# Five matmuls in place of six per weight tile in a float32 decoder trunk

### What is the reference?

```python
z = h @ w_in                                   # q, k, v, indexer, gates, convolution, merge gates
y_att  = (attn * silu(zga)) @ w_attn_out
y_conv = (silu(d) * silu(zgc)) @ w_conv_out
g_att, g_conv = split(sigmoid(zmerge))
out = (g_att * y_att + g_conv * y_conv) @ w_out
x = x + gate * out
```

### What was edited?

An accumulator's 544 tokens are now split into 250 and 294. In PSUM the first 250 end a bank and the other 294 begin the next, so both lie side by side. In merge and output groups one matmul streams the high and the low part of the first 250 tokens as 500 columns against the high weights; their products lie in two separate pieces of 250 columns of the bank, and VectorE adds them later, after scaling each. Input groups keep six matmuls, of 250 and 294 columns, in another order. The gates' load for the convolution branch waits for the merge of the group before, since the gates' buffer now also holds products.

```diff
-        def accv(m):
-            return acc[:, 2 * m:2 * m + 2, 0:HALF]
+        def accv(m, rows_=slice(0, P)):
+            return acc[rows_, 2 * m:2 * m + 2, :].rearrange("p a n -> p (a n)")[:, 512 - TWICE:512 - TWICE + TOK]
+        def early(m):
+            return acc[:, 2 * m, 512 - TWICE:512]
+        def early_hi(m):
+            return acc[:, 2 * m, 512 - 2 * TWICE:512 - TWICE]
+        def early_both(m):
+            return acc[:, 2 * m, 512 - 2 * TWICE:512]
+        def late(m):
+            return acc[:, 2 * m + 1, 0:TOK - TWICE]
...
-                    for x, (w, r) in enumerate(((w_hi_t, x_hi), (w_hi_t, x_lo), (w_lo_t, x_hi))):
-                        for h in range(2):
-                            last = pe.matmul(acc[:, 2 * m + h, 0:HALF], w[:, c % 2, k, P * m:P * m + P], r[:, kt, h * HALF:(h + 1) * HALF],
-                                             start=first and k == 0 and x == 0, stop=last_i and k == 3 and x == 2)
+                    hi, lo = (w[:, c % 2, k, P * m:P * m + P] for w in (w_hi_t, w_lo_t))
+                    opens, closes = first and k == 0, last_i and k == 3
+                    if n >= N_MG:
+                        pe.matmul(early_both(m), hi, x[:, :, kt, 0:TWICE], start=opens, stop=False)
+                    else:
+                        pe.matmul(early(m), hi, x[:, 0, kt, 0:TWICE], start=opens, stop=False)
+                    pe.matmul(late(m), hi, x[:, 0, kt, TWICE:TOK], start=opens, stop=False)
+                    if n < N_MG:
+                        pe.matmul(early(m), hi, x[:, 1, kt, 0:TWICE], start=False, stop=False)
+                    pe.matmul(early(m), lo, x[:, 0, kt, 0:TWICE], start=False, stop=closes)
+                    pe.matmul(late(m), hi, x[:, 1, kt, TWICE:TOK], start=False, stop=False)
+                    last = pe.matmul(late(m), lo, x[:, 0, kt, TWICE:TOK], start=False, stop=closes)
...
             def merge_conv(l, c, m):
-                dve.tensor_tensor(pair(tmp[:, m, :]), accv(m), pair(gates[:, m, :]), ALU.mult).then_inc(acc_free[m], 1)
+                st.then(dve.tensor_tensor(tmp[:, m, :], accv(m), gates[:, m, :], ALU.mult))
+                st.wait()
+                dve.tensor_tensor(gates[:, m, first], early_hi(m), gates[:, m, first], ALU.mult).then_inc(acc_free[m], 1)
+                st.wait()
+                dve.wait_ge(acc_free[m], acc_set(l, n) + 1)
+                st.then(dve.tensor_tensor(tmp[:, m, first], tmp[:, m, first], gates[:, m, first], ALU.add))
...
             def new_x(l, c, m):
-                st.then(dve.scalar_tensor_tensor(out=pair(x_v[:, k, :]), in0=accv(m), scalar=g[:, 0:1], in1=pair(old), op0=ALU.mult, op1=ALU.add))
+                st.then(dve.scalar_tensor_tensor(out=x_v[:, k, :], in0=accv(m), scalar=g[:, 0:1], in1=old, op0=ALU.mult, op1=ALU.add))
+                st.wait()
+                st.then(dve.scalar_tensor_tensor(out=x_v[:, k, 0:TWICE], in0=early_hi(m), scalar=g[:, 0:1], in1=x_v[:, k, 0:TWICE], op0=ALU.mult, op1=ALU.add))
...
             def load_gates(l, c, conv_half):
                 if c == 0:
                     sp.wait_ge(S.k_turned, 32 * l + 32)
-                elif conv_half:
-                    sp.wait_ge(S.acc1_free, acc_set(l, N_MG + c - 1, 0) + 1)
                 else:
                     sp.wait_ge(S.merged, 16 * l + 2 * c)
```

More of the change, by code:

```diff
@@ L18 @@
 HALF = TOK // 2
+TWICE = 250
 KT = DM // P
@@ L375, in at @@
                 return area.enter_context(nc.sbuf_tensor(name, shape, dt))
-        act_hi = at(0, "act_hi", [P, KT, TOK], F32R)
+        act_both = at(0, "act", [P, 2, KT, TOK], F32R)
+        act_hi, act_lo = act_both[:, 0], act_both[:, 1]
         x_v = at(0, "x_v", [P, KT, TOK])
-        act_lo = at(8704, "act_lo", [P, KT, TOK], F32R)
         raw = at(17408, "raw", [P, 4, 4, 256])
@@ L464, in trunk_kernel @@
         yc = at(C + 11072, "yc", [P, CT_, TOK])
-        m_hi = at(C, "m_hi", [P, KT, TOK], F32R)
-        m_lo = at(C + 8704, "m_lo", [P, KT, TOK], F32R)
+        m_both = at(C, "merged", [P, 2, KT, TOK], F32R)
+        m_hi, m_lo = m_both[:, 0], m_both[:, 1]
         gates = at(C + 17408, "gates", [P, 4, TOK])
@@ L679, in load_x_old @@
             def load_x_old(l, c):
-                if c == 0:
-                    sp.wait_ge(S.acc1_free, acc_set(l, N_OUT - 1, 0) + 1)
-                elif c == 1:
+                if c < 2:
                     sp.wait_ge(S.merged, 16 * l + 16)
@@ L804, in aside @@
                     load_gates(l, 0, False)
-                if 0 <= c < 7 and i == 2:
-                    load_gates(l, c + 1, True)
                 if 1 <= c < 8 and i == 0:
+                    load_gates(l, c, True)
                     load_gates(l, c, False)
-                if n == N_OUT - 1 and i == 2:
-                    load_x_old(l, 0)
                 c = n - N_OUT
                 if c == 0 and i == 0:
+                    load_x_old(l, 0)
                     load_x_old(l, 1)
@@ L921, in evict @@
                     if n == N_KI:
-                        act.activation(pair(wi_new[:, :]), acc[ID:ID + IH, 0:2, 0:HALF], ACT.Copy, scale=IH ** -0.5 * ID ** -0.5).then_inc(acc_free[1], 1)
+                        act.activation(wi_new[:, :], accv(0, slice(ID, ID + IH)), ACT.Copy, scale=IH ** -0.5 * ID ** -0.5).then_inc(acc_free[1], 1)
                     if n > 0:
@@ L927, in evict @@
                     if gain is None:
-                        act.activation(pair(stage[:, m, :]), accv(m), ACT.Copy).then_inc(acc_free[m], 1)
+                        act.activation(stage[:, m, :], accv(m), ACT.Copy).then_inc(acc_free[m], 1)
                     else:
-                        act.activation(pair(stage[:, m, :]), accv(m), ACT.Copy, scale=par[:, l, gain:gain + 1])
-                        act.activation(pair(stage[:, 2 + m, :]), accv(m), ACT.Square).then_inc(acc_free[m], 1)
+                        act.activation(stage[:, m, :], accv(m), ACT.Copy, scale=par[:, l, gain:gain + 1])
+                        act.activation(stage[:, 2 + m, :], accv(m), ACT.Square).then_inc(acc_free[m], 1)
                 elif n < N_MA:
@@ L937, in evict @@
                         need(act, S.u_done, 8 * l + c - 1)
-                        act.activation(pair(gate[:, c % 2, :]), accv(0), ACT.Sigmoid).then_inc(acc_free[0], 1)
+                        act.activation(gate[:, c % 2, :], accv(0), ACT.Sigmoid).then_inc(acc_free[0], 1)
                 elif n < N_MG:
@@ L963, in evict @@
                         func = ACT.Sigmoid
-                    act.activation(pair(gate[:, place, :]), accv(m), func).then_inc(acc_free[m], 1)
+                    act.activation(gate[:, place, :], accv(m), func).then_inc(acc_free[m], 1)
                 elif n < N_OUT:
@@ L989, in deviation @@
                 act.wait_ge(S.ssq_ps, l + 1)
-                act.activation(pair(rstd[:, :]), accv(0), ACT.Sqrt, scale=1.0 / DM, bias=eps[:, :]).then_inc(S.rstd_x, 1)
+                act.activation(rstd[:, :], accv(0), ACT.Sqrt, scale=1.0 / DM, bias=eps[:, :]).then_inc(S.rstd_x, 1)
             def layer_input(l, tiles):
@@ L1191, in half_chunk @@
                     need(pe, acc_free[m], acc_set(l, n, part))
-                x_hi, x_lo = (m_hi, m_lo) if n >= N_OUT else (act_hi, act_lo)
+                x = m_both if n >= N_OUT else act_both
                 for k in range(4):
@@ L1217, in sum_squares @@
                     pe.wait_ge(S.acc0_free, acc_set(l - 1, NG - 1) + 1)
-                for h in range(2):
-                    pe.matmul(acc[:, h, 0:HALF], ones, ssq[:, h * HALF:(h + 1) * HALF], start=True, stop=False)
+                pe.matmul(early(0), ones, ssq[:, 0:TWICE], start=True, stop=False)
+                pe.matmul(late(0), ones, ssq[:, TWICE:TOK], start=True, stop=False)
                 pe.wait_ge(S.sq_ready, 16 * l + 16)
-                for h in range(2):
-                    last = pe.matmul(acc[:, h, 0:HALF], ones, sq[:, h * HALF:(h + 1) * HALF], start=False, stop=True)
-                last.then_inc(S.ssq_ps, 1)
+                pe.matmul(early(0), ones, sq[:, 0:TWICE], start=False, stop=True)
+                pe.matmul(late(0), ones, sq[:, TWICE:TOK], start=False, stop=True).then_inc(S.ssq_ps, 1)
             def ada(d):
@@ L1723, in make_u @@
                 sig, u = gate[:, s, :], conv[:, c + 1, :]
-                st.then(dve.tensor_tensor(u[:, HIST:HIST + HALF], acc[:, 2, 0:HALF], sig[:, 0:HALF], ALU.mult))
-                st.then(dve.tensor_tensor(u[:, HIST + HALF:HIST + SEQ], acc[:, 3, 0:SEQ - HALF], sig[:, HALF:SEQ], ALU.mult))
-                dve.tensor_tensor(u_s[:, s, :], acc[:, 3, SEQ - HALF:HALF], sig[:, SEQ:TOK], ALU.mult).then_inc(S.acc1_free, 1)
+                st.then(dve.tensor_tensor(u[:, HIST:HIST + SEQ], accv(1)[:, 0:SEQ], sig[:, 0:SEQ], ALU.mult))
+                dve.tensor_tensor(u_s[:, s, :], accv(1)[:, SEQ:TOK], sig[:, SEQ:TOK], ALU.mult).then_inc(S.acc1_free, 1)
                 st.then(dve.memset(u[:, 0:HIST], 0.0))
@@ L2033, in merge_conv @@
```

(19 more changed lines are left out.)

### Where does the old version spend its time?

The page is one execution under the profiler, slowest core; times in us unless marked ns, Lnnn a source line. Parts: engine busy times, 40 slices in busy tenths (PEclk is TensorE's granted clock), DMA queues, the critical chain, the costliest instruction groups (busy, mean ns, idle before and its releaser), DMA issues. The chain is left out here.

```text
span 3389.7 us, 66031 instructions
## 1 busy us (share of the span) xinstructions
PE 3305.2 (98%) x26750; PEld 3081.6 (91%) x26750; DVE 1900.9 (56%) x2535; ACT 1007.2 (30%) x1380; POOL 1228.7 (36%) x508
## 2 busy tenths in 40 slices
PE   6799999999999999999999999999999999999998
PEld 3699999989989989998888999898999998899998
DVE  1423568999988343332325345789989864432311
ACT  3222322223552333222213222322245423332211
POOL 0233333445323333333333333334462233334433
PEclk9899999999999999999999999999999999999999
DMA  9854545666544995559895545466664459844444
GB/s 324 292 130 117 129 115 129 162 158 172 144 118 119 282 268 192 195 189 306 290 296 156 129 117 134 98 147 164 160 170 128 123 178 261 242 159 134 127 131 93
DMA packets 871725, 591.20 MB, mean 174 GB/s; under 512 B 362524, under 2 KB 840753, under 8 KB 865435
## 3 DMA queue, kind: packets, MB, share of 16 engines
q1 hardware_dynamic: 604956, 553.13, 54.5%
q10 hardware_dynamic: 266464, 33.84, 6.4%
HBM read 544.27 MB, written 116.39 MB: 195 GB/s over the span
## 5 line engine op out<-in xcount | busy, mean ns | idle before, releaser
L888 POOL TENSOR_TENSOR w_lo_t<-raw,w_hi_t 128x1024 fp32r<-128x1024 f32 (+1 forms) x472 | 1183.6, 2508 | 2136.9 <-ACT w_hi_t L902 2136.9
L1199 PE MATMUL acc<-act_hi,w_hi_t 128*128 128x272 f32 x6464 | 1371.2, 293 | 26.2 <-POOL w_lo_t L888 13.5
L1199 PE MATMUL acc<-act_hi,w_lo_t 128*128 128x272 f32 x6464 | 1340.2, 289 | 0.0
L1199 PE MATMUL acc<-act_lo,w_hi_t 128*128 128x272 f32 x6464 | 1336.2, 288 | 0.0
L1199 PEld LDWEIGHTS acc<-act_hi,w_hi_t 128*128 128x128 f32 x6464 | 1019.2, 189 | 86.3 <-issue 59.3
L1199 PEld LDWEIGHTS acc<-act_lo,w_hi_t 128*128 128x128 f32 x6464 | 1018.4, 189 | 0.0
L1199 PEld LDWEIGHTS acc<-act_hi,w_lo_t 128*128 128x128 f32 x6464 | 1012.9, 189 | 0.0
L902 ACT ACTIVATE w_hi_t<-raw 128x1024 fp32r<-128x1024 f32 (+1 forms) x472 | 496.6, 1052 | 1692.2 <-PE acc L1199 1669.4
L1768 DVE SCALAR_TENSOR_TENSOR conv<-conv,cw 128x512 f32<-128x512 f32 x240 | 239.0, 996 | 18.2 <-POOL w_lo_t L888 18.2
L1199 PE MATMUL acc<-m_hi,w_hi_t 128*128 128x272 f32 x1024 | 215.2, 292 | 0.0
L1199 PE MATMUL acc<-m_lo,w_hi_t 128*128 128x272 f32 x1024 | 211.5, 287 | 0.0
(11 more groups left out here) (241 smaller groups left out, 2435.5 us busy)
## 6 DMA issues: line engine op xcount, KB each, us to landing
raw<-in_w_in_dram SPq DMA_DIRECT2D x272, 512.0 KB, 3.8
ada_ring<-in_w_ada_dram SPq DMA_DIRECT2D x95, 512.0 KB, 7.2
raw<-in_w_in_dram SPq DMA_DIRECT2D x136, 256.0 KB, 3.3
k_near<-in_cache_k_dram ACTq DMA_DIRECT2D x256, 128.0 KB
v_near<-in_cache_v_dram SPq DMA_DIRECT2D x256, 128.0 KB
k_ring<-k_near SPq DMA_DIRECT2D x64, 512.0 KB, 7.3
v_page<-v_near SPq DMA_DIRECT2D x64, 512.0 KB, 6.5
raw<-in_w_out_dram SPq DMA_DIRECT2D x64, 512.0 KB, 4.2
```

Of the source, the lines that this page charges most:

```text
L888: pool.tensor_tensor(w_lo_t[:, m % 2, :, 0:n], raw[:, m % 4, :, 0:n], w_hi_t[:, m % 2, :, 0:n].bitcast(F32), ALU.subtract).then_inc(S.w_lo, 1)
L1199: last = pe.matmul(acc[:, 2 * m + h, 0:HALF], w[:, c % 2, k, P * m:P * m + P], r[:, kt, h * HALF:(h + 1) * HALF], start=first and k == 0 a ...
```

### How long did it take before?

| what | value |
|---|---|
| time, median of 3 runs | 3393.57 us (3393.39 to 3394.35) |
| span of the profiled execution | 3389.7 us |
| TensorE busy | 3305.2 us, 98% of the span |
| VectorE, ScalarE, GpSimd busy | 1900.9, 1007.2 and 1228.7 us |
| DMA | 591.20 MB, mean 174 GB/s |
| last 390 us, chain that ended last | 97.8% the matmuls of the groups |

### What was predicted before the run?

TensorE was taken as the bound, paced by weight loads: 41 to 45 us saved over 1024 tiles, less 4 to 6 us for VectorE at layer ends and DMA together, gave 3356 us, range 3346 to 3386; 0.80 faster.

### What happened to the run time?

Run time went up by 0.55%.

The changed kernel takes 3412.09 us (median of 4, 3410.04 to 3414.25) against 3393.61 us for the kernel before in the same runs: a ratio of 1.0055, 95% interval 1.0041 to 1.0070. It is slower by 18.5 us. The profiled execution's span is 3408.3 us (3389.7 before). The forecast was 3356 us.

A forecast was written before the change was run, and what follows sets the result against it.

The forecast's parts named there:

- the weight load as a floor of 125 ns: TensorE, all groups: one weight load beside a stream takes at least 125 ns, hiding columns below about 300.
- a tile forecast at 708 to 712 ns: Merge and output groups: 752 ns a tile falls by 40 to 44 ns, 41 to 45 us over 1024 tiles.
- Input groups neither gain nor lose: Input groups keep six matmuls; 294 columns take 122.5 ns, just under the 125 ns floor, so no change.
- The slower one, 3460 us: 12 ns a matmul plus a 125 ns floor: 2720 input tiles lose 27 ns each; no own chance, slower 0.14.
- The other one, 3382 us: A plain cost of 12 ns per matmul with no floor: only 12 us saved; no own chance given.
- VectorE's second product: Merge and output groups: an estimated 0.4 us per accumulator beside 0.72 us, hidden within about 3 us.
- the later gate loads: Gate loads start later, yet with some 5 us before their use.
- The first layer's output groups: They share DMA with the modulation weights and may keep a few us of the gain.
- The layers' ends: VectorE's second product does not hide at each layer's end, costing about 1 us there.

### Why was the prediction wrong?

**The main cause.** TensorE's time here goes by the columns that it streams, about 0.46 ns each, and the change streams as many as before, 1632 a weight tile (128 by 128 weights). So the sixth matmul was nearly free, and taking it out of the merge and output groups (a layer's three last projections) gave little. Cutting the tokens into 250 and 294 instead of 272 and 272 cost more than that, most of all in the 86 input groups (the wide projection at a layer's start), where no matmul was taken out. With the input groups put back to 272 and 272 alone, the ratio to the kernel before fell from 1.0055 to 1.0012. With the cut at 256 instead of 250 everywhere, and no other edit, it was 0.9990, no loss at all: input groups went from 24.21 to 24.11 us, the second layer's merge groups from 24.16 to 24.00 and its output groups from 24.21 to 23.79.

In numbers, by groups of the second layer: plain input groups went from 24.05 to 24.21 us, 0.16 times 85 (two of the 86 are halves) or 13.6 us. In merge and output groups taking the sixth matmul out at this cut gave 0.16 and 0.32 us a group, 7.7 us over 32 groups. But the same groups with six matmuls at this cut, in the new order and with the separate piece in PSUM, took 24.32 and 24.53 us where they had taken 24.05 and 24.11 with six matmuls of 272, and that is 11.1 us lost. How much of the 11.1 is the cut and how much the order or the piece is not shown. The balance, 13.6 plus 11.1 less 7.7, is 17.0 of the 18.5 us.

**The step that failed: the weight load as a floor of 125 ns, with columns below about 300 hidden under it.** The prediction read the 125 ns between matmuls of 272 columns as the time of a weight load, because 272 columns at one a cycle would need only 113 and because loads beside 16-column matmuls were 112 ns apart. 112 is not 125, and the 13 ns between them had no row behind them. After the change, matmuls of 250 columns, each with a load, start 115 ns apart in the median: below the supposed floor. The 500 columns took 228 ns, not 208, and 294 took 137, not 125. The load fits beside the stream; the stream itself takes 1.1 cycles a column at a granted clock of 1.00. So a tile forecast at 708 to 712 ns took 755 (24.16 us of a merge group over its 32 tiles). With the one matmul of 500 columns split into two of 250 again, a tile grew by 5 ns in merge groups and 10 in output groups, where the floor asks for 40. Whether a lower floor lies near 112 ns, no run here tried.

The Trainium skill, "TensorE: Matmul & The Clock Gate", section "Back-to-back issue gap", has the isolated warm spacing of matmuls go as N/2.4 + 2.5 ns. The trace agrees with the form (time by columns, a few ns a matmul) but not with the size: by that formula the estimates are 211, 125 and 107 ns for 500, 294 and 250 columns, and the trace has 228, 137 and 115. The same section of the Trainium skill has a sustained stream at N = 512 go at about 131 ns a matmul; here 512 columns took 233 ns when the cut was at 256, so the measurement decides against it for these operands. By the Trainium skill, "TensorE: Matmul & The Clock Gate", section "LDWEIGHTS (loading the stationary operand)", a load of 128 columns is an estimated 107 ns; the 112 ns of the loads in the trace are near that.

**Input groups neither gain nor lose: wrong.** The prediction had 294 columns, 122.5 ns, just fit under the same floor. They took 137, and input groups lost 5 ns a tile; over 2720 tiles this is the largest part of the result. It is neither the start of the reads (with the second part read from token 240 most plain groups stayed at 24.21 us, and some took 24.32) nor the place of the sums in PSUM (moved to columns 256 and 0: 24.21). Nor is it the unequal cut as such (256 and 288: 24.11, as with 272 and 272 in the same order). What is left are the lengths 250 and 294, or where those reads end, as far as single changes tell. Which of their properties matters, such as which multiple they miss, is open. A third of the loss, 0.05 us a group, stays with 272 and 272 in the new order and place.

**The rivals that the prediction named.** The slower one, 3460 us, had a fixed 12 ns a matmul together with the same floor, and put the loss in the input groups too: the right place, but 27 ns a tile where 5 were measured, and by a mechanism that fell with the floor. The other one, 3382 us by a plain cost of 12 ns a matmul, was nearest for the merged matmul: 5 and 10 ns a tile were measured, and it left out the cost of the cut.

**What held.** VectorE's second product took 0.42 us in merge groups and 0.48 in output groups (0.4 was estimated), and hid: TensorE was busy throughout the second layer's merge and output groups. VectorE waited once for one of the later gate loads, 3.4 us; TensorE waited for none. The first layer's output groups, which share DMA with the modulation weights, did not grow: the second one took 31.16 us against 31.19.

**The layers' ends.** The prediction put down about 1 us for each. From the first matmul of the first layer's last output group to the next layer's first matmul it took 2.1 us more than before (43.89 against 41.83), and a small addition on VectorE took 2.12 us there instead of 0.19; why is open. After the last matmul's start the kernel's end grew by 0.6 us.

### What carries over to other kernels?

Before pricing a matmul less, find out whether the pace follows columns or matmuls: a spacing of one length alone cannot tell a load floor from a slow stream, so look for a second length with the same operands, or run one. If merging streams the same columns, expect only a few ns for each matmul saved, and price first what the new lengths do to all the matmuls that are not merged. Try neighbouring cuts: moving this one by six tokens, from 250 to 256, turned a loss of 0.55% into no loss, for a reason that stays open.

### What did the runs show of the hardware that was not expected?

Matmuls on these operands (float32r, the rounded float32 type that the high and low parts are kept in) stream at about 1.1 cycles a column at a granted clock of 1.00, 2.4 GHz: medians from start to start of 115, 125, 133, 137, 228 and 233 ns for 250, 272, 288, 294, 500 and 512 columns. What takes the extra tenth is open.

The time of an undisturbed group comes in steps of 53 ns, which is 128 cycles at 2.4 GHz: 23.787, 24.000, 24.053, 24.107, 24.160, 24.213, 24.320 and 24.533 us in these kernels are 446, 450, 451, 452, 453, 454, 456 and 460 such steps. One kernel is an exception: with the second part read from token 240 the output groups took 24.17 to 24.18 us. So most differences between groups are whole steps, 1.7 ns a tile, and the 0.05 us above are one step; what steps them was not tried.

The same edit was worth different amounts in merge and output groups (5 and 10 ns a tile for the sixth matmul at the cut of 250), though both run the same matmuls, on tokens in other places of SBUF; why is open.
